# Small products of a chunked delta rule: another order, and one of them in blocks

### What does this kernel compute?

```python
# lmat: strictly lower triangular, from k, beta and the decays of a chunk
tmat = triangular_solve(eye + lmat, eye)                 # "T", the inverse
u = einsum('bhncm,bhnmd->bhncd', tmat, v_beta)           # inverse times V
w = einsum('bhncm,bhnmd->bhncd', tmat, k_beta * exp(gc))
qk = einsum('bhncd,bhnmd->bhncm', q, k) * decay          # "pairs"
def step(s, xs):                                         # one chunk after another
    v_new = u_c - einsum('bhcd,bhde->bhce', w_c, s)
    o_c = einsum('bhcd,bhde->bhce', qd_c, s) + einsum('bhcm,bhme->bhce', qk_c, v_new)
    s = s * gl_c + einsum('bhcd,bhce->bhde', kd_c, v_new)
    return s, o_c
```

### Which lines change?

Five places on TensorE change; nothing else does. The state products alternate between even and odd heads, so between upper and lower rows of the array. The products of keys and new values alternate between the two halves of columns. The products of pairs and new values no longer follow each chunk: all four chunks of a tile are done after its last, each head going through the four blocks on the diagonal. The inverse times V is done with the four 32 x 32 blocks on the diagonal in place of the full 128 x 128 matrix (four times as many products). The sample's products with its states alternate between the two halves.

```diff
--- before.py
+++ after.py
@@ -1515,18 +1515,22 @@
                     q, par = h // 2, h % 2
                     T = Tbd[:, t % 2, par * PR + q, :]
                     if w == 0:
-                        last = nc.tensor.matmul(ps[:, 7, h * HD:(h + 1) * HD], T, Vb[:, t % HT, h * HD:(h + 1) * HD], start=True, stop=True)
+                        for b in range(CPT):
+                            r = slice(b * C, (b + 1) * C)
+                            last = nc.tensor.matmul(ps[r, 7, h * HD:(h + 1) * HD], T[r, r], Vb[r, t % HT, h * HD:(h + 1) * HD],
+                                                    start=True, stop=True)
                     else:
                         last = nc.tensor.matmul(ps[par * HD:(par + 1) * HD, 7, q * P:(q + 1) * P], Kbe[:, t % HT, h * HD:(h + 1) * HD], T,
                                                 start=True, stop=True)
                 last.then_inc(uw_mm, 1)
 
-            def state_product(par, bank, src, r, first):
-
-                rows = slice(par * HD, (par + 1) * HD)
+            def state_product(bank, src, r, first):
+
                 for q in range(PR):
-                    last = nc.tensor.matmul(ps[r, bank + par, q * HD:(q + 1) * HD], src[rows, q, r], S[rows, q, :],
-                                            start=(first or q == 0), stop=first, skip_group_check=True)
+                    for par in range(2):
+                        rows = slice(par * HD, (par + 1) * HD)
+                        last = nc.tensor.matmul(ps[r, bank + par, q * HD:(q + 1) * HD], src[rows, q, r], S[rows, q, :],
+                                                start=(first or q == 0), stop=first, skip_group_check=True)
                 return last
 
             def chunk_state(t, b):
@@ -1534,15 +1538,12 @@
                 if b == 0:
                     pe.wait_ge(b7, SEVEN[("uw", t, 1)] + 1)
                 pe.wait_ge(s_up, n + 1)
-                for par in range(2):
-                    last = state_product(par, 2, WT[:, t % 2, :, :], r, True)
-                last.then_inc(ws_mm, 1)
+                state_product(2, WT[:, t % 2, :, :], r, True).then_inc(ws_mm, 1)
                 if b:
                     chunk_queries(t, r)
 
             def chunk_queries(t, r):
-                for par in range(2):
-                    state_product(par, 4, QdT[:, t % HT, :, :], r, False)
+                state_product(4, QdT[:, t % HT, :, :], r, False)
 
             def chunk_values(t, b):
                 n, r = chunk_of(t, b), slice(b * C, (b + 1) * C)
@@ -1550,19 +1551,23 @@
                     wait(pe, o_n, GATE[t])
                     chunk_queries(t, r)
                 pe.wait_ge(vn_d, n + 1)
-                for par in range(2):
-                    for q in range(PR):
-                        h = 2 * q + par
-                        last = nc.tensor.matmul(ps[par * HD:(par + 1) * HD, 2, q * HD:(q + 1) * HD], Kd[r, t % HT, h * HD:(h + 1) * HD],
-                                                Vn[r, h * HD:(h + 1) * HD], start=True, stop=True, skip_group_check=True)
+                for h in range(H):
+                    q, par = h // 2, h % 2
+                    last = nc.tensor.matmul(ps[par * HD:(par + 1) * HD, 2, q * HD:(q + 1) * HD], Kd[r, t % HT, h * HD:(h + 1) * HD],
+                                            Vn[r, h * HD:(h + 1) * HD], start=True, stop=True, skip_group_check=True)
                 last.then_inc(ds_mm, 1)
-                for par in range(2):
-                    for q in range(PR):
-                        h = 2 * q + par
+                if b == CPT - 1:
+                    tile_values(t)
+
+            def tile_values(t):
+
+                for h in range(H):
+                    q, par = h // 2, h % 2
+                    for b in range(CPT):
+                        r = slice(b * C, (b + 1) * C)
                         last = nc.tensor.matmul(ps[r, 4 + par, q * HD:(q + 1) * HD], LQ[r, t % HT, par * PR + q, 0, :], Vn[r, h * HD:(h + 1) * HD],
                                                 start=False, stop=True, skip_group_check=True)
-                if b == CPT - 1:
-                    last.then_inc(o_mm, 1)
+                last.then_inc(o_mm, 1)
 
             def transpose_out(t):
                 n = tokens_of(t)[0]
@@ -1601,11 +1606,11 @@
                 elif k == 5:
                     pe.wait_ge(sp_act, 3)
                     pe.wait_ge(ld_s, 16 * 2 * PR)
-                    for par in range(2):
-                        rows = slice(par * HD, (par + 1) * HD)
-                        for q in range(PR):
-                            for b in range(DB):
-                                cols = slice(b * DS, (b + 1) * DS)
+                    for q in range(PR):
+                        for b in range(DB):
+                            cols = slice(b * DS, (b + 1) * DS)
+                            for par in range(2):
+                                rows = slice(par * HD, (par + 1) * HD)
                                 last = nc.tensor.matmul(ps[rows, 2, q * 2 * NS:(q + 1) * 2 * NS].rearrange("p (w t) -> p w t", w=2)[:, :, cols],
                                                         S0[rows, q, b, :], WQ[rows, q, :, cols], start=True, stop=True)
                     last.then_inc(sp_mm, 1)
```

### What does the profiler show before the change?

The page is one execution under the profiler, slowest core; times in us unless marked ns, Lnnn a source line. Parts: engine busy times, 40 slices in busy tenths (PEclk is TensorE's granted clock), DMA queues, the critical chain, the costliest instruction groups (busy, mean ns, idle before and its releaser), DMA issues.

```text
span 1641.7 us, 27251 instructions
## 1 busy us (share of the span) xinstructions
PE 1532.3 (93%) x11338; PEld 1341.1 (82%) x11338; DVE 985.2 (60%) x1713; ACT 700.3 (43%) x1088; POOL 62.2 (4%) x84
## 2 busy tenths in 40 slices
PE   4998978999989998888999999899999999999997
PEld 3786777999877676666778877689999999999986
DVE  4765998787565647687956454666543434434653
ACT  5655534534546314345313244556531413224455
POOL 0000100000000040010000000000000000000000
PEclk9999989999899989999999999999999999999999
DMA  6254435233123433522331213333333333233322
GB/s 200 85 146 123 112 98 149 77 90 86 40 63 91 83 76 82 135 79 77 92 104 46 81 34 88 109 111 116 104 89 91 90 91 85 86 88 91 95 68 87
DMA packets 282511, 153.41 MB, mean 93 GB/s; under 512 B 37428, under 2 KB 273132, under 8 KB 282381
## 3 DMA queue, kind: packets, MB, share of 16 engines
q1 hardware_dynamic: 282245, 151.15, 32.6%
q10 hardware_dynamic: 144, 0.52, 0.1%
HBM read 135.06 MB, written 17.00 MB: 93 GB/s over the span
## 4 chain that ended last, share of the span: by engine, by line
PE 71%; DVE 13%; ACT 7%; issue 4%; DMA 3%; SPq 1%; POOL 1%; DVEq 0%; ACTq 0%; POOLq 0%
PE ps L1384 59%; PE ps L1528 3%; DVE of L2095 2%; PE ps L1562 2%; PE ps L1556 2%; DVE w_lo L1732 1%; DVE Xp L2010 1%; DMA qt<-qkv_dram 1%; DVE prod L2009 1%; PE ps L1518 1%; DMA Lp<-lt_dram 1%; POOL VnM L977 1%; PE ps L1609 1%; PE ps L1472 1%; ACT w_hi L1003 1%
## 5 line engine op out<-in xcount | busy, mean ns | idle before, releaser
L1003 ACT ACTIVATE w_hi<-w_raw 128x1024 fp32r<-128x1024 f32 (+3 forms) x258 | 231.5, 900 | 225.4 <-DMA w_raw<-in_w_down 112.2
L1732 DVE TENSOR_TENSOR w_lo<-w_raw,w_hi 128x1024 fp32r<-128x1024 f32 (+3 forms) x258 | 266.2, 1032 | 76.8 <-ACT w_hi L1003 75.8
L1384 PE MATMUL ps<-hh_hi,w_hi 128*128 128x256 f32 (+1 forms) x960 | 178.1, 328 | 7.3 <-DVE yb L1784 3.5
L1384 PE MATMUL ps<-hh_lo,w_hi 128*128 128x256 f32 (+1 forms) x960 | 179.8, 327 | 0.0
L1384 PE MATMUL ps<-hh_hi,w_lo 128*128 128x256 f32 (+1 forms) x960 | 176.1, 326 | 0.0
L2095 DVE SCALAR_TENSOR_TENSOR of<-gl,wdw,of 128x512 f32<-128x512 f32 x240 | 174.2, 766 | 1.1
L1384 PEld LDWEIGHTS ps<-hh_hi,w_hi 128*128 128x128 f32 x960 | 145.1, 189 | 25.9 <-issue 8.3
L1384 PE MATMUL ps<-u_hi,w_hi 128*128 128x512 f32 (+2 forms) x768 | 154.1, 336 | 12.8 <-DVE xT L1770 4.6
L1770 DVE TENSOR_TENSOR xT<-xT,ps 128x512 f32<-128x512 f32 (+2 forms) x152 | 83.9, 552 | 131.0 <-PE ps L1384 130.8
L1384 PEld LDWEIGHTS ps<-hh_hi,w_lo 128*128 128x128 f32 x960 | 146.7, 190 | 15.1 <-issue 1.5
L1384 PEld LDWEIGHTS ps<-hh_lo,w_hi 128*128 128x128 f32 x960 | 145.8, 190 | 14.5 <-issue 1.3
(11 more groups left out here) (289 smaller groups left out, 1931.8 us busy)
## 6 DMA issues: line engine op xcount, KB each, us to landing
w_raw<-in_w_up SPq DMA_DIRECT2D x64, 512.0 KB, 4.0
w_raw<-in_w_in SPq DMA_DIRECT2D x48, 512.0 KB, 4.1
w_raw<-in_w_down SPq DMA_DIRECT2D x64, 256.0 KB, 2.6
w_raw<-in_w_down SPq DMA_DIRECT2D x32, 512.0 KB, 4.1
w_raw<-in_w_out SPq DMA_DIRECT2D x16, 512.0 KB, 4.1
w_raw<-in_w_ple_gate SPq DMA_DIRECT2D x16, 512.0 KB, 4.1
qt<-qkv_dram SPq DMA_DIRECT2D x8, 768.0 KB, 6.0
xin<-in_x_prompt SPq DMA_DIRECT2D x8, 512.0 KB, 6.5
```

Of the source, the lines that this page charges most:

```text
L1003: nc.scalar.activation(w_hi[job.slot][:, 0:job.kts, 0:job.m], w_raw[job.slot][:, 0:job.kts, 0:job.m], ACT.Copy).then_inc(w_hid, 1)
L1384: last = nc.tensor.matmul(dst, weights[w][:, k, 0:m], rows[:, lo:hi], start=n == 0, stop=n == size - 1)
L1732: nc.vector.tensor_tensor(w_lo[job.slot][:, 0:job.kts, 0:job.m], w_raw[job.slot][:, 0:job.kts, 0:job.m], w_hi[job.slot][:, 0:job.kts, 0:jo ...
```

### How long did it take before?

| what | value |
|---|---|
| median of 3 runs | 1643.57 us (1642.87 to 1647.38) |
| span of the profiled execution | 1641.7 us |
| TensorE busy (PE), weight loads (PEld) | 1532.3 us (93%), 1341.1 us (82%) |
| VectorE, ScalarE, GpSimd busy | 985.2, 700.3, 62.2 us |
| chain that ended last | PE 71%, DVE 13%, ACT 7%, issue 4%, DMA 3% |
| the same by line: 1384, 1528, 1562, 1556, 1518, 1609 | 59%, 3%, 2%, 2%, 1%, 1% |
| line 1609 (the sample's products with its states), 128 instructions | 10.5 us busy |

### What happened to the run time?

The kernel now needs 3.5% less time.

The changed kernel takes 1583.61 us (1582.19 to 1588.25), beside 1643.22 us for the kernel before in the same comparison: a ratio of 0.9646, 95% interval 0.9625 to 0.9668. The prediction said 1585 us.

What follows compares the result with a forecast made beforehand. TensorE was taken to bound both scans; 25 + 15 + 26 + 8 + 5 = 79 us come off it, of which about 59 us arrive, giving 1585 us, between 1566 and 1610.

Steps and rivals of the forecast that it cites:

- the place of the next product sets its cost: TensorE's small products: 14 ns each when stepping through places (line 1507), 56 to 130 ns staying in one place.
- That TensorE sets the time in both scans: Delta rule's scans: TensorE busy 123.0 of 128 us and 176.8 of 180, so work removed shortens the kernel nearly one for one.
- The four-block terms and the sample's: Pairs times values 35 to 9 us, inverse times V 17 to 9, the sample's 128 products 10.5 to 5.
- The two-place terms: A twofold change of place gives about half: state products 57 to about 32 us, keys times new values 31 to 16.
- What arrives: Of 79 us off TensorE about 59: half to two thirds of the first scan's 37, most of the second's, and the sample's.
- That holding the products of pairs and new values to a tile's end costs nothing on the chain: Pair products at a tile's end: no cost on the chain, since only the tile's gate reads them.
- The way to the other side: Places sharing rows or columns overlap nothing; inverse times V costs 35 us, not 17; kernel about 1662 us; chance of slower 0.03.

### Why was the prediction right?

**The main cause, shown: on this array the place of the next product sets its cost.** The kernel became 59.6 us faster because TensorE does the small products of the delta rule in less time (141.9 to 81.3 us busy, the five changed lines added), with no fewer instructions. Of the products of pairs and new values, 16 instructions in one place took 1.08 us before, and 64 over four blocks in turn took 1.10 us after. The last one of a group runs for 0.22 us by itself; so in one place instructions start 57 ns apart, over four blocks 14 ns. Over two places it is 28 ns: W times state, done twice, took 14.3 us more for 512 more instructions. These three numbers (57, four times 14, twice 28) come to one: a place takes a new instruction some 56 ns after its last, and other places can start theirs in between. Over the eight places of line 1507 the gain stops short, at 11 ns (7.1 us for 8 groups of 64). What fills these 56 ns (loading weights or passing columns) no run separates. With nothing but the loops turned so that the blocks are done one after another, the pairs times values went from 8.8 to 25.4 us and the kernel became 21 us longer; the same with the inverse times V, from 8.8 to 26.3 us and 23 us. With the orders over two places put back (state products, keys times new values, the sample's products) it became 22 us longer; each of these costs is uncertain by some 6 us. The prediction read this rule off a group that the change doesn't touch, the pair products of line 1507 at 14 ns each, and it held.

**That TensorE sets the time in both scans: right.** In the profiled executions its busy time fell by 61.3 us and the span by 55.2 (59.6 between the medians). In the second scan 29.8 us less work made the stretch 30.6 us shorter.

**The four-block terms and the sample's: right.** For the pairs times values 35 to 9 us were forecast, for the inverse times V 17 to 9, and 8.8 us each were measured; the sample's products went from 10.5 to 4.9 us, and 5 was forecast.

**The two-place terms: mis-sized, the step that failed.** "If a fourfold to eightfold change of place gives a quarter, a twofold one should give about half" is true of the spacing: with W times state done twice, each of the added instructions cost 28 ns, half of 56. It is not true of a whole group: the forecast divided busy time by count, and a group of 16 instructions has 0.19 us of busy time besides, the rest of its last instruction's run, which no order inside the group removes. So the keys times new values went from 31.4 to 22.2 us and not to 16. For the state products a gain of 25 us was forecast and 16.5 us came by the sum of the two forms, of which only 11.5 us are time of the engine (48.1 to 36.7 us for the whole line): W and queries overlapped already before, at the seam of their groups, and the sum counted that twice. All five groups by line fell by 60.6 us (141.9 to 81.3), not 79. Some of that is still counted twice, where one line's group starts under the end of another's: with the large products' 6.0 us it comes to more than the 61.3 us by which TensorE's whole busy time fell.

**What arrives: underrated.** Half to two thirds of the first scan's work was counted; 23.5 of 28.9 us arrived, and the rest went into waits for the convolution's norm on ScalarE and for VectorE. All of the second scan's arrived. In these sums is a term that the prediction didn't have: the large products, which nothing changed, were 6 us shorter (1309.9 to 1303.9 us busy), and in the second scan the granted clock rose from 0.97 to 1.00. That the forecast of 59 us is so close to the 59.6 measured is luck in part: a sum that was too large (79 us) met a share that was too small.

**That holding the products of pairs and new values to a tile's end costs nothing on the chain: not tested by itself.** In the kernel with only their loops turned they stand at the end of a tile too, and there they took 25.4 us and not the 35.3 us of the products after each chunk, so TensorE gains by it. What this step alone is worth in the kernel's time was not tried.

**The way to the other side** (places that share rows or columns overlap nothing, so the 32 x 32 blocks of the inverse cost 35 us, not 17) did not come about, because its condition failed: the state products alternate between places that share their columns and went from 28.3 to 20.4 us for W, and the keys times new values alternate between places that share their rows and went from 31.4 to 22.2 us. The blocks on the diagonal share neither, so it didn't bear on them. It has a true half: done block by block, so in one place for 16 instructions, the blocks cost 26.3 us, more than the full matrix.

### What carries over to other kernels?

Where small products leave most of the array empty, put the loop over places (halves of rows, of columns, blocks on a diagonal) innermost, and look for a group in the same profile that already does so: its busy time over its count gives the price to expect. Cutting a block-diagonal matrix into its blocks pays only in that order. Charge each group a fixed price besides (here 0.19 us of busy time, of which some 0.12 us hold TensorE where a group of another shape follows and 0.02 us where the shape stays), and gather small groups into large ones where nothing waits for them; take the engine time of neighbouring groups from the busy time of the line, since sums by form count overlaps twice, and sums over lines still some of them.

### What did the runs show of the hardware?

**Products of another place can start ahead of earlier ones.** In the kernel before, the program gives all 16 instructions with W and then all 16 with the queries, the last of the first in the lower rows, the first of the second in the upper. Its timeline:

```profile
291.57 0.72 PE L1528 MATMUL ps<-S,WT 64*32 64x64 f32 x13
292.08 0.24 PE L1528 MATMUL ps<-S,QdT 64*32 64x64 f32 x1
292.13 0.22 PE L1528 MATMUL ps<-S,WT 64*32 64x64 f32 x1
292.16 0.22 PE L1528 MATMUL ps<-S,QdT 64*32 64x64 f32 x1
292.19 0.22 PE L1528 MATMUL ps<-S,WT 64*32 64x64 f32 x1
292.22 0.22 PE L1528 MATMUL ps<-S,QdT 64*32 64x64 f32 x1
292.24 0.22 PE L1528 MATMUL ps<-S,WT 64*32 64x64 f32 x1
292.27 0.69 PE L1528 MATMUL ps<-S,QdT 64*32 64x64 f32 x13
```

The first instruction with the queries starts at 292.08 us, before the last three with W (292.13, 292.19 and 292.24), and between 292.13 and 292.27 us the starts are about 30 ns apart. The Trainium skill (TensorE: Matmul & The Clock Gate, Part 3, The mechanism) says that matmuls start in program order; these records differ.

**A change of shape costs time.** In the changed kernel, at the start of a tile and in the middle of one:

```profile
812.67 0.64 PE L1532 MATMUL ps<-S,QdT 64*32 64x64 f32 x16
813.24 0.68 PE L1556 MATMUL ps<-Vn,Kd 32*64 32x64 f32 x16
...
816.81 0.64 PE L1532 MATMUL ps<-S,WT 64*32 64x64 f32 x16
817.28 0.61 PE L1532 MATMUL ps<-S,QdT 64*32 64x64 f32 x16
```

16 instructions are followed after 0.57 us by a group of another shape, but after 0.47 us by one of the same shape. At 28 ns each the 16 take 0.45 us, so of the 0.19 us that each group is busy beyond that, 0.12 hold TensorE where the shape changes and 0.02 where it stays; the rest lies under the next group. The Trainium skill (TensorEngine Tiling (Array Packing), Tiling Modes) says that a change of tiling mode drains the engine; the 0.10 us between these two agree with it in that the change costs time.

**The clock can fall while TensorE is busy.** With the inverse times V done block by block, TensorE worked on these small products for 3.17 us without a pause. The windows view of that stretch and of one of large products just after it (stretch, length, busy PE, PEld, DVE, ACT, POOL, granted clock, DMA):

```profile
264.02:267.13 3.11, 3.11 (x66) 3.02 (x65) 3.11 (x5) 0.00 (x0) 0.00 (x0) 1.00 0.91 263
268.85:270.70 1.85, 1.85 (x9) 1.85 (x9) 1.78 (x5) 1.82 (x3) 0.00 (x0) 0.50 0.00 0
```

The granted clock went from 1.00 (2.4 GHz) to 0.50 (1.2 GHz), and the eight instructions of large products took 2.12 us; in the changed kernel, after 1.10 us of the same small products, they ran at 1.00 and took 1.22 us. The large products of the whole kernel, a windows view of line 1384 (stretch, length, busy PE, PEld, granted clock, DMA): before, with the change, with the loops of the pairs times values turned, with those of the inverse turned, with the orders over two places put back, and with W times state done twice:

```profile
0.00:1640.00 1640.00, 1309.94 (x7704) 1138.62 (x7704) 0.97 0.33 93
0.00:1640.00 1640.00, 1303.92 (x7704) 1134.65 (x7704) 0.97 0.33 94
0.00:1640.00 1640.00, 1309.83 (x7704) 1139.71 (x7704) 0.97 0.33 94
0.00:1640.00 1640.00, 1309.68 (x7704) 1140.44 (x7704) 0.97 0.34 94
0.00:1640.00 1640.00, 1297.39 (x7704) 1129.94 (x7704) 0.97 0.34 94
0.00:1640.00 1640.00, 1301.55 (x7704) 1133.01 (x7704) 0.97 0.34 94
```

The three kernels that do products on 32 x 32 blocks one place at a time have 1309.7 to 1309.9 us, and in the second scan a granted clock of 0.97, 0.96 and 0.96; the three others have 1297.4 to 1303.9 us and 1.00 each. So some 6 us of the gain, and of what each turned loop cost, may have come by the clock. That is an argument and not shown: one execution of each was profiled, where the clock falls differs between runs, and over all timed executions the mean clocks of the kernel with the inverse's loops turned (0.967 to 0.974) are hardly below those of the changed kernel (0.969 to 0.973).
